# A hybrid decoder layer on eight cores: attention of one chunk merged step by step with the FFN of the chunk before and the projections of the next, weights kept as bf16 in DRAM

### What is the reference?

```python
xn = rms_norm(h, ln1_w)
proj = xn @ w_in                     # 1024 -> 2840, split into q, three k/v pairs, gates, retention q, k, v, gate
# NSA: 8 query heads, 2 KV heads, dim 64; q and k are RMS-normed and rotated (rope)
k_cmp = silu((blocks(kc) + pe_k) @ cmp_wk1) @ cmp_wk2      # blocks of 32, stride 16; v_cmp likewise
p_cmp = masked_softmax(q @ k_cmp.T * scale, cmask)         # branch c
score = where(forced, 1e4, where(valid, p_cmp @ overlap, -1))
sel_idx = top_k(score, 8)                                  # 8 key blocks of 64 per query
o_sel = softmax attention over the selected blocks         # branch s
o_win = softmax attention over the last 256 keys           # branch w
o_nsa = g0 * o_cmp + g1 * o_sel + g2 * o_win               # g = sigmoid(gates)
# retention, per 128 tokens and head (4 heads, qk 64, v 128):
inner = (q @ k.T) * dmat
y = inner @ v + (q @ state) * xi;  state = gamma_c * state + (k * zeta).T @ v
o_ret = silu(gate) * groupnorm(y) * ret_norm_w
h = h + concat(o_nsa, o_ret) @ w_out                       # 1024 -> 1024
hn = rms_norm(h, ln2_w)
h = h + square(relu(hn @ w_up)) @ w_down                   # 1024 -> 4096 -> 1024
```

### What was edited?

The steps of three chunks are merged into one global order. In iteration `it` (from -1 to 8) the attention of chunk `it` is one list, and the FFN part of chunk `it-1` (its `T` m, `wout`, `ln` h, `up`, `down`) followed by the projections of chunk `it+1` is the other; each step carries a cost in microseconds of PE, and `merged` takes steps from the two lists in proportion to these costs, in so far as `after` allows. Iteration -1 has the projections of chunk 0 alone, iteration 0 has no FFN part, iteration 8 the FFN part of chunk 7 alone. Beside it:

- Weights are cast by POOL's DMAs for chunk 0 alone; each item is then written from `WS` to a bf16 copy `wcache` in DRAM, and for chunks 1 to 7 SP's queue loads it from there.
- FFN in 4 parts: 8 `up`, then `down` in groups of 8 matmuls, so that DVE adds 256 times instead of 512. The square of ReLU moves from ACT to POOL.
- Rope: the norm's factor is applied after the rotation (one DVE operation more, the multiply on 64 rows), 11 tasks instead of 12, and no DMA moves the upper half.
- ACT: one table, loaded once. Silu, sigmoid and the inverse roots are made of Exp and Ln, and of additions and products on POOL and DVE. Retention's statistics are taken on DVE (`bn_stats`), 4 heads are evacuated by one ACT operation.
- Attention: the causal mask of branch c is part of its score matmul (no L532); narrow score tiles of branches w and s share a bank, so that there are 832 exps (L950) instead of 1056. Keys and values lie in rings of 5 and 3 chunks.
- PSUM: rings S (3 banks, scores and retention), P (2, attention sums), F (3, all dense work). `T8` is single, x is loaded in rows of 128 tokens (`xr`, two buffers), out is stored in 4 parts a chunk.

```diff
-        keys = ["CK0", "CV0"]
-        for n in range(NT):
-            keys += [(n, k) for k in ("S0", "S1", "S2", "S3", "S4", "S5", "CK", "CV", "O0", "O1")]
-            for fc in range(8):
-                keys += [(n, "U", fc), (n, "D", fc)]
+        keys = []
+        for it in range(-1, NT + 1):
+            if it >= 1:
+                keys += [(k, it - 1) for k in FFN_KEYS]
+            if it + 1 < NT:
+                keys += [(k, it + 1) for k in PROJ_KEYS]
...
-        turn = {"A": 0, "B": 0}
+        turn = {"S": 0, "P": 0, "F": 0}
+        RING = {"S": (0, 3), "P": (3, 2), "F": (5, 3)}
 
         def ring(which):
+            first, n = RING[which]
             turn[which] += 1
-            return (turn[which] - 1) % 5 if which == "A" else 5 + (turn[which] - 1) % 3
...
+                                        ("score", n, g, r, stage, k)))
+                            pend.append((width / 128 * 0.033 * (2 if stage == "c" else 1),
...
+                        flush(0)
+                        out.append((0.0, ("topk", n, g)))
...
-        def order():
+                        flush(0)
+                        out.append((0.25, ("maskT", n, g)))
+            flush(0)
+            todo = [(0.3, ("ret", n, s, p)) for s in range(4) for p in range(6)]
+            every = max(1, int(len(out) * 0.55) // len(todo))
+            mixed = []
+            for i, st in enumerate(out):
+                mixed.append(st)
+                if i >= 4 and i % every == 0 and todo:
+                    mixed.append(todo.pop(0))
+            return mixed + todo
...
+        def dense_ffn(n):
+            o = []
+            for t in range(2):
+                o.append((0.5, ("T", n, "m", t)))
...
+                o.append((3.4, ("wout", n, t)))
...
+                o.append((0.0, ("ln", n, "h", t)))
+                if t >= 1:
+                    o.append((0.5, ("T", n, "h", t - 1)))
+            o.append(("gap", 4.0))
+            o.append((0.5, ("T", n, "h", 3)))
+            for p in range(5):
+                if p < 4:
+                    for fc in (2 * p, 2 * p + 1):
+                        o.append((0.0, ("wuse", (f"U{fc}", n))))
+                        for fs in range(4):
+                            o.append((1.71, ("up", n, fc, fs)))
+                        o.append((0.0, ("wfree", (f"U{fc}", n))))
...
+                    for t in range(4):
+                        for nh in range(2):
+                            o.append((1.71, ("down", n, p - 1, t, nh)))
+                        if p == 4:
+                            o.append((0.0, ("store", n, t)))
...
+                    for fc in (2 * p - 2, 2 * p - 1):
+                        o.append((0.0, ("wfree", (f"D{fc}", n))))
+            return o
+
...
+        def dense_proj(m):
+            o = []
+
...
+            add(("tail", m), ("wuse", ("B", m)), ("proj", m, 0), ("vc", m))
+            add(("wuse", ("C", m)), ("proj", m, 1), ("rn", m, 0), ("proj", m, 2), ("rn", m, 1), ("rot", m, 0))
+            add(("kvg", m, 0), ("rn", m, 2), ("rot", m, 1), ("kvg", m, 1), ("rot", m, 2), ("kvg", m, 2), ("kvg", m, 3))
+            add(("wfree", ("B", m)), ("wfree", ("C", m)), ("gate2", m))
...
+        def dense(it):
+            o = []
+            if it + 1 < NT:
+                o.append((0.0, ("cs", it + 1)))
+            if it >= 1:
+                if it < NT:
+                    o.append(("gap", 3.0))
+                o += dense_ffn(it - 1)
+            elif it + 1 < NT:
+                for t in range(4):
+                    o.append((0.0, ("ln", it + 1, "x", t)))
+                    if t >= 1:
+                        o.append((0.5, ("T", it + 1, "x", t - 1)))
+                o.append((0.5, ("T", it + 1, "x", 3)))
+            if it + 1 < NT:
+                o += dense_proj(it + 1)
+            return o
...
+        def merged(a, f, past):
+            ta = sum(c for c, _ in a)
+            tf = sum(c for c, _ in f if c != "gap")
+            k = tf / ta if ta else 0.0
+            f = [(s * k, None) if c == "gap" else (c, s) for c, s in f]
+            tf = sum(c for c, _ in f)
+            ia = jf = 0
+            da = df = 0.0
+            while ia < len(a) or jf < len(f):
+                can_a = ia < len(a) and (after(a[ia][1]) is None or after(a[ia][1]) in past)
+                can_f = jf < len(f) and (f[jf][1] is None or after(f[jf][1]) is None or after(f[jf][1]) in past)
+                if can_a and (not can_f or da * tf <= df * ta):
+                    c, st = a[ia]
+                    da += c
+                    ia += 1
+                else:
+                    c, st = f[jf]
+                    df += c
+                    jf += 1
+                if st is not None:
+                    past.add(st)
+                    yield st
+
...
+            for it in range(-1, NT + 1):
+                yield from merged(attention(it) if 0 <= it < NT else [], dense(it), past)
...
-                    for fs in range(4):
-                        mm = pe.matmul(bank[b], actT[fc % 2][:, fs, t * 128:(t + 1) * 128],
-                                       w[:, fs, nh * 512:(nh + 1) * 512], start=fs == 0, stop=fs == 3,
+                    for i in range(8):
...
+                        mm = pe.matmul(bank[b], actT[p % 2][:, i, t * 128:(t + 1) * 128],
+                                       w[:, i % 4, nh * 512:(nh + 1) * 512], start=i == 0, stop=i == 7,
...
+            act.preload_act_table_set("natural_log_exp_and_others")
...
                 elif kind == "up":
                     _, n, fc, fs = st
                     b, ready = tok["up", n, fc, fs]
                     act.wait_ge(*ready)
-                    act.wait_ge(*at("act_up"))
-                    act.activation(relu_t, bank[b], AF.Relu).then_inc(*up("act_up"))
-                    evac[b] = at("act_up")
-                    act.wait_ge(*at("act_up"))
-                    if fs == 0 and ("actT_read", fc % 2) in tok:
-                        act.wait_ge(*tok["actT_read", fc % 2])
-                    act.activation(actT[fc % 2][:, fs, :], relu_t, AF.Square).then_inc(*up("act_up"))
-                    tok["actT", n, fc] = at("act_up")
+                    if ("relu_read", fs % 2) in tok:
+                        act.wait_ge(*tok["relu_read", fs % 2])
+                    act.activation(relu_t[fs % 2], bank[b], AF.Relu).then_inc(*up("act_up"))
+                    evac[b] = tok["relu", n, fc, fs] = at("act_up")
...
+                kind, n = key
+                if n > 0:
+                    return
...
+                elif kind == "ret" and st[3] == 3:
+                    _, n, s, p = st
+                    m, ms = (n, s + 1) if s < 3 else (n + 1, 0)
+                    pool.wait_ge(*tok["state", m, ms])
+                    pool.wait_ge(*tok["y", n, s][1])
+                    pool.tensor_copy(state_bf, state).then_inc(*up("pool_ret"))
...
+                elif kind == "up":
+                    _, n, fc, fs = st
+                    p, i = fc // 2, fc % 2 * 4 + fs
+                    pool.wait_ge(*tok["relu", n, fc, fs])
+                    if i == 0 and ("actT_read", p % 2) in tok:
+                        pool.wait_ge(*tok["actT_read", p % 2])
+                    pool.tensor_tensor(actT[p % 2][:, i, :], relu_t[fs % 2], relu_t[fs % 2],
+                                       ALU.mult).then_inc(*up("pool_up"))
+                    tok["actT", n, p, i] = tok["relu_read", fs % 2] = at("pool_up")
...
+                wide = 2240 if kind == "B" else 4096
+                sp.dma_start(slot[:, 0:wide], cache_d[cache_row[kind], :, 0:wide]).then_inc(*up(name, 16))
...
+                elif kind == "wuse" and st[1][1] == 0:
+                    key = st[1]
+                    i = item[key]
+                    sp.wait_ge(*tok["w", key])
+                    wide = 2240 if key[0] == "B" else 4096
+                    sp.dma_start(cache_d[cache_row[key[0]], :, 0:wide], WS[i % 4][:, 0:wide]
+                                 ).then_inc(*up(f"ws_out{i % 4}", 16))
```

1561 lines of the change are left out of this document (865 added, 696 removed).

### Where does the old version spend its time?

One profiled execution on the slowest core, in us unless ns is written; L12 is line 12 of the kernel. 1 busy time (PEld: TensorE's weight loads), 2 busy tenths in 40 slices (PEclk: granted clock), 3 DMA queues, 4 the chain that ended last, 5 costly groups with the idle time before them and its releaser, 6 DMA issues.

```text
span 3087.7 us, 48440 instructions; the slowest of 8 cores (3023.4 to 3087.7 us)
## 1 busy us (share of the span) xinstructions
PE 2420.9 (78%) x14336; PEld 1199.7 (39%) x14336; DVE 1269.6 (41%) x3059; ACT 1451.5 (47%) x3177; POOL 239.2 (8%) x284
## 2 busy tenths in 40 slices
PE   2768977789778897778977788777887788877889
PEld 1433433334334343444433333334334343333444
DVE  2543463335533346322454445434345333543234
ACT  1454334643366433576334633365333763337742
POOL 2000110001100011000010001000010000100000
PEclk9858995689956899569996599857998579985799
DMA  9804994069920599303996089910998008990067
GB/s 161 119 8 73 151 149 67 8 94 149 155 43 8 85 148 155 52 8 42 149 161 88 8 125 155 141 20 12 140 160 135 1 8 135 150 151 4 1 88 131
DMA packets 285845, 280.91 MB, mean 91 GB/s; under 512 B 75232, under 2 KB 240224, under 8 KB 285344
## 3 DMA queue, kind: packets, MB, share of 16 engines
q0 software_dynamic: 265280, 221.30, 54.4%
q1 hardware_dynamic: 20320, 56.51, 6.1%
HBM read 477.05 MB, written 16.78 MB: 160 GB/s over the span
## 4 chain that ended last, share of the span: by engine, by line
PE 55%; DMA 13%; ACT 11%; DVE 10%; issue 9%; DVEq 1%; POOL 1%; ACTq 0%; SPq 0%; POOLq 0%
PE pb L670 15%; PE pb L684 12%; PE pb L553 6%; PE pb L576 5%; DMA sb_WS<-cmp_wk 5%; DMA sb_QT<-sb_uptmp 3%; DMA out<-sb_xh 3%; PE pb L540 2%; ACT sb_tokb L712 2%; PE pb L410 2%; PE pb L491 2%; ACT sb_PT L796 2%; PE pb L543 1%; DVE sb_T L913 1%; DMA sb_WS<-cmp_wv 1%
## 5 line engine op out<-in xcount | busy, mean ns | idle before, releaser
L796 ACT ACTIVATE sb_PT<-pb 128x512 bf16<-128x512 f32 (+3 forms) x1056 | 475.2, 495 | 252.3 <-PE pb L576 70.8
L684 PE MATMUL pb<-sb_WS,sb_actT 128*128 128x512 bf16 x2048 | 465.8, 385 | 51.8 <-DVE sb_xh L1096 51.8
L670 PE MATMUL pb<-sb_T,sb_WS 128*128 128x512 bf16 x2048 | 469.3, 390 | 11.0 <-DVE sb_T L913 11.0
L1096 DVE TENSOR_TENSOR sb_xh<-sb_xh,pb 128x512 f32<-128x512 f32 x512 | 346.1, 686 | 312.5 <-PE pb L684 307.4
L848 ACT ACTIVATE sb_relu_t<-pb 128x512 f32<-128x512 f32 x256 | 152.9, 597 | 531.5 <-PE pb L670 531.1
L553 PE MATMUL pb<-sb_QT,sb_ksT 96*128 96x512 bf16 x640 | 313.7, 504 | 48.5 <-ACT sb_QT L804 41.1
L684 PEld LDWEIGHTS pb<-sb_WS,sb_actT 128*128 128x128 bf16 x2048 | 199.7, 99 | 300.9 <-issue 78.5
L670 PEld LDWEIGHTS pb<-sb_T,sb_WS 128*128 128x128 bf16 x2048 | 204.2, 100 | 266.5 <-issue 37.2
L576 PE MATMUL pb<-sb_vs_aug,sb_PT 128*128 128x65 bf16 x2176 | 206.1, 219 | 73.0 <-ACT sb_PT L796 64.0
L576 PEld LDWEIGHTS pb<-sb_vs_aug,sb_PT 128*128 128x128 bf16 x2176 | 153.9, 114 | 234.6 <-issue 211.4
L410 PE MATMUL pb<-sb_T,sb_WS 128*128 128x512 bf16 x768 | 203.4, 415 | 52.2 <-DMA sb_WS<-w_in 49.7
(11 more groups left out here) (177 smaller groups left out, 3162.1 us busy)
## 6 DMA issues: line engine op xcount, KB each, us to landing
sb_WS<-w_up POOLq DMA_DIRECT2D x64, 1024.0 KB, 11.6
sb_WS<-w_down POOLq DMA_DIRECT2D x64, 1024.0 KB, 10.9
sb_WS<-w_in POOLq DMA_DIRECT2D x40, 1024.0 KB, 15.3
sb_xh<-x SPq DMA_DIRECT2D x8, 2048.0 KB, 17.1
sb_WS<-w_out POOLq DMA_DIRECT2D x16, 1024.0 KB, 15.9
out<-sb_xh SPq DMA_DIRECT2D x8, 2048.0 KB, 13.6
sb_xs<-x SPq DMA_DIRECT2D x28, 512.0 KB, 8.2
sb_WS<-cmp_wk POOLq DMA_DIRECT2D x9, 1024.0 KB, 21.0
```

What stands on the lines that cost most here:

```text
L670: mm = pe.matmul(bank[b], w[:, kc, fs * 128:(fs + 1) * 128], T8[1][:, kc, :], start=kc == 0, stop=kc == 7, skip_group_check=True)
L684: mm = pe.matmul(bank[b], actT[fc % 2][:, fs, t * 128:(t + 1) * 128], w[:, fs, nh * 512:(nh + 1) * 512], start=fs == 0, stop=fs == 3, skip ...
L796: act.activation(PT[slot][:, lo:hi], bank[b][:, lo:hi], AF.Exp, scale=0.125).then_inc(*up("act_exp"))
L1096: dve.tensor_tensor(dst, dst, bank[b], ALU.add).then_inc(*up("dve_res"))
```

### How fast was the old version?

| | before |
|---|---|
| median of 3 runs | 3100.99 us (3098.88 to 3106.73) |
| profiled execution: span of its slowest core (core 6) | 3087.7 us |
| spans of the eight cores | 3023.4 to 3087.7 us |
| PE busy | 2420.9 us, 78%, 14336 matmuls |
| ACT busy | 1451.5 us, 47% |
| DVE busy | 1269.6 us, 41% |
| POOL busy | 239.2 us, 8% |
| mean granted TensorE clock, core 6 | 0.802 |
| DMA | 280.91 MB, mean 91 GB/s |
| chain that ended last | PE 55%, DMA 13%, ACT 11%, DVE 10%, issue 9% |

### What was predicted before the run?

PE's work, 1778 us at 2.4 GHz, was the floor; start 105, iteration 0 110, iteration 1 270, iterations 2 to 7 1480 and iteration 8 145 us gave a 2110 us span, 2120 us in all; range 1960 to 2400 us.

### Did it help?

Change in run time: -24.7%.

The changed kernel takes 2331.99 us (median of 4 runs, lowest 2329.79), the kernel before 3103.86 us beside it. In some runs one die has a lower clock and the time is some per cent longer (one of four here each: 2493.46 us after, 3184.78 us before); they stand in the medians and not in the ratios. The ratio is 0.7529, 95% interval 0.7498 to 0.7561. Forecast were 2120 us and a range of 1960 to 2400 us.

The account below looks back on a forecast made before the run.

Parts of the forecast that it names:

- PE's work as the floor: Whole span: PE's matmuls sum to 1778 us at 2.4 GHz, of which 1413 us are 6544 wide ones.
- 832 short ones, 0.062 us each at full clock, 51 us: Term of PE's work: some 832 short matmuls, most in the compression, priced from 32 taking 3.95 us at half clock.
- All at 2.4 GHz: Whole span: all of PE's 1778 us of work is priced at full clock, as seen in dense stretches before.
- one at half for more than 0.56 of the work: Rival, slower than before: the merge keeps PE at 1.2 GHz; 3200 us with a share of 0.6; chance 0.03.
- the first rival: Granted clock does not hold with all eight cores dense; dense work at 0.80, about 2440 us; chance 0.14.
- PE's waits in iterations 2 to 7: Listed waits of 25 us an iteration, 145 us for the six, beside 1335 us of PE's work: 1480 us.
- Start and iteration 0: Start: first products at some 30 us, 105 us in all; iteration 0: DVE is the bound, 110 us.
- Iteration 1: DMA bounds it: 137 us of casts and 107 us on the other queue, 244 together; 270 us with buffer waits.
- ACT, DVE, POOL and DMA hidden: ACT and DVE some 1100 us each, POOL's squares 460 us, DMA 107 us of some 245 in iterations 2 to 7.
- The second and third rival: Second: DVE becomes the pacemaker, 2250 us, chance 0.12. Third: weight loads through SP's queue come late, 2280 us, chance 0.08.
- The story behind it: Attention runs at about half clock with half-empty engines, dense work with DMA beside it; the change puts one under the other.
- the prediction's own case: PE is the bound: 2120 us, from 1960 us to 2230 us with 45 us of waits an iteration; chance 0.62.

Follow-up runs that it names:

- e7_ln_buf4: Changed kernel with the gate's add moved from POOL into ACT's logarithm and four buffers instead of two for ge and xw: 2296.1 us, 0.7437.
- e10_start: Changed kernel with both gate edits and gate projections ahead of retention values; besides, casting loads of compression weights wait for x rows: 0.7396.
- e4_cast: Changed kernel without the bf16 copy: POOL casts the weights for every chunk, nothing is written to the copy: 2340.1 us, 0.7589.
- e5_sqact: Changed kernel with the FFN's squares moved back from POOL to ACT: 2329.1 us, 0.7550.
- e3_unmerged: Changed kernel with the merge undone, attention issued first as far as its dependences allow: 2643.8 us, 0.8575.
- e8_unm_cast: Changed kernel with merge and bf16 copy both undone, the other edits kept: 2729.8 us, 0.8870.

### Why was the prediction right, and where not?

**PE's work as the floor: right in its bulk, 66 us short.** The wide matmuls and the last iteration came near what was summed (core 3: 1433 us at full clock against 1413; 145.5 us for iteration 8 against 145). The term "832 short ones, 0.062 us each at full clock, 51 us" is wrong in two ways. It halved 3.95 us of the earlier trace rows because the clock there was half; the stretch takes 3.93 us at full clock too. And it gave one price to three kinds: 512 matmuls of 64 columns, which start 0.118 us apart at either clock (60 us), 256 of 24 columns and 64 of one column, which are followed 0.03 us later by the next. One of those of 24 columns on core 3:

```profile
1900.67 0.17 PE L565 MATMUL pb<-sb_WS,sb_T 128*128 128x24 bf16 x1
1900.70 0.27 PE L563 MATMUL pb<-sb_WS,sb_T 128*128 128x256 bf16 x1
```

The two errors partly cancel: the 832 take 69 us, 18 us more than the term. The other 48 us are spread over all kinds. At each of 278 places PE stops with the latency of its last matmul still listed as busy (a wide one is listed with 0.38 us and the next can start after 0.216), which is 46 us by an estimate of 0.165 us a stop; the sum, made of distances between starts, left that out.

**"All at 2.4 GHz": the step that failed most.** The prediction argued that the clock would reach 1.00 in dense work, and weighed two clocks beside it: one that does not hold there, and one at half for more than 0.56 of the work. It reaches 1.00, and holds: core 2 and core 6 of the changed kernel, 90 us in the middle of an FFN, as all others show it:

```profile
core 2: us, PE busy (x) PEld busy (x) DVE busy (x) ACT busy (x) POOL busy (x), PEclk, DMA share, GB/s
1220.00:1310.00 90.00, 90.00 (x531) 44.09 (x529) 36.41 (x91) 32.34 (x66) 32.32 (x33) 1.00 0.40 142
...
core 6: us, PE busy (x) PEld busy (x) DVE busy (x) ACT busy (x) POOL busy (x), PEclk, DMA share, GB/s
1220.00:1310.00 90.00, 89.41 (x522) 44.13 (x529) 36.38 (x95) 32.83 (x66) 32.59 (x34) 1.00 0.40 142
```

So the first rival fell. The Trainium skill (TensorE: Matmul & The Clock Gate, Part 1) has a die at 13/16 once three of its cores are dense; this trace, with eight cores dense at 1.00, disagrees. What was left out is the small version: where PE pauses for a few us (seam, norms, start), a stretch of 3 to 27 us at half clock often follows. Core 3 has 40 such stretches, 389 us together; most of its pauses of 1.5 us or more (48 of 59) stand just ahead of one or in it, and PE's work in them costs 106 us more than in the sum, as if 0.06 of the work ran at half clock. A wait was priced at its length; with the clock behind it, it costs over a quarter more (106 on 381). The sign that the prediction itself set, a clock over 0.95 in iterations 2 to 7, did not come: it was 0.92 to 0.95.

**PE's waits in iterations 2 to 7: the list was incomplete.** It had 145 us; the same six windows on core 3 give 188 us (length less PE busy). By PE's waits from 589 to 2185 us, exps cost 52 us where the list has 24, rope 32 for 24, branch c 23 for 36, mask rows 15 for 24; x rows and the weights of q, 42 us in the list, do not show; and norms with `T` (13), the compression's chain (11) and retention's `kz` (9) do, which it did not have. Most of the surplus on the exps is the gate's chain: POOL's work was given one price and found hidden, without a look at what is queued behind it at an iteration's end. `e7_ln_buf4` gained 28 us over the kernel by shortening it.

**Start and iteration 0: mis-sized.** The first projection was set at 30 us and begins at 56.3: ACT starts only when the last constants have landed, at 35.6 us, and the third and fourth x rows land at 48.7 and 50.8 us beside the casting loads; `e10_start`, which delays two of these, begins 7 us earlier. Iteration 0 was forecast as DVE's, with 110 us. DVE's work was sized rightly (100.2 us of the 105 expected), but it is not full: 161.7 us long, with PE, DVE and ACT at 104, 100 and 76 us and the clock at 0.76. With only projections beside it, attention there is what the old stage was, each step waiting for the one before. That is the prediction's own argument for the merge, not applied to the iteration that has little to merge.

**Iteration 1: the cost of the writes as foreseen, the bound wrong.** The sum made DMA the bound, with 244 us of transfers and 26 us for buffers that wait for their own write. The DMA share is 0.74 instead of "near 1", and the iteration takes 293.1 us against 270. PE is listed busy 240 us of it on core 3 (forecast: 213), and of the rest 21.6 us are waits for `w_down`. A write to the copy lands after 11.0 us, and `e4_cast`, without the writes, has 269.9 us there: the writes cost some 23 us. What the sum had too small was PE's own time.

**ACT, DVE, POOL and DMA hidden: right on the whole,** for squares and copy shown by `e5_sqact` and `e4_cast`; not for the gate's operations at an iteration's end. The second and third rival fell with it: DVE is not full in any iteration, and no wait for a load from the copy is among PE's larger ones.

**The story behind it: too simple.** The prediction said that the kernel pays for attention at half clock and that the change puts dense work under it. `e3_unmerged` and `e8_unm_cast` show that of the 0.247 the merge gives 0.105 to 0.128, and that with neither merge nor copy the clock in attention is up from 0.64 to 0.87 and the stage down by 46 us. That the lighter ACT does this is likely, since it falls by 28 us there, but not shown by itself. The time in the range is in part luck: the prediction's own case ended at 2230 us, and 2332 us is above it. The range reached to 2400 us for the sake of the first rival, a clock that does not hold in dense work, and that did not happen.

Together, on core 3: 106 us of half clock, 49 us of idle time and 66 us of work that the floor lacked (18 of them short products) are the 220 us of missing span, but for rounding.

### What carries over to other kernels?

Once a merge makes PE the bound, forecast the time at half clock too: count the places where PE still pauses for some us, since in this trace 381 us of pauses went with 389 us at 1.2 GHz. Do not halve the time of short matmuls because the clock was half; look for the same stretch at the other level. Check that a record holds all matmuls before busy and idle times of two cores or kernels are subtracted: 247 missing ones were worth 24 us here, more than most effects sought. And where two waits guard one place (an operation and the depth of its buffers), removing one may show nothing: test both together before the place is called innocent, and do not expect gains of single edits to add when they spend the same cover.

### What did the runs show of the hardware?

Short matmuls: 32 of 64 columns, read at a stride of 16, take 3.93 us at 1.00 and 3.95 us at 0.50 of the clock.

POOL holds DVE up. A product of two tiles of four columns takes 166 ns alone. Here it starts just behind a POOL operation:

```profile
1302.80 1.04 POOL L1427 TENSOR_TENSOR sb_actT<-sb_relu_t 128x512 bf16<-128x512 f32 x1 [0.69 <-ACT sb_relu_t L984]
1302.85 1.01 DVE L1199 TENSOR_TENSOR sb_ff<-sb_rdi,sb_gates 128x4 f32<-128x4 f32 x1
```

It ends 20 ns after POOL's. Of the 192 such products in the trace 23 take longer than 166 to 169 ns, and each of these overlaps with a POOL operation; they take 857 ns on the mean. (The 544 ns in the expectation for `e5_sqact` are the mean of 42 beside POOL, and 19 of those were not held up.) Products with one input in PSUM (425 ns, `sb_otmp`) do not change beside POOL. With the squares on ACT the mean of all 192 falls from 249 to 181 ns. The Trainium skill (SBUF — State Buffer, Who interferes with whom) says that a DVE instruction with two SBUF inputs contends with a POOL instruction that reads SBUF, and that the later one blocks until the first has finished; the trace agrees, to the end of the instruction.

POOL's price depends on the operation: for one 128x512 tile 1.04 us for a product with itself, 1.27 us for a product of two tiles, 1.92 us for an add with a minimum.
